# A table copy spread over a long kernel: which stages its 128 pieces are issued in

## The chip, the core and the metric

The kernel runs on one core of one Trainium2 chip. The metric is the device time of one execution in microseconds. The kernel before took 3210.14 us as the median of three runs (3208.05 to 3211.75).

## What is computed

A first block (retention, then forgetting attention) and a second block (stick-breaking attention, a gated delta rule, gates, a merge, and a layer of retrieved experts) on 512 tokens of width 1024, all in float32. The end of the second block matters here, because it says what the copied tables are for:

```python
def peer_ffn(h, w_q, keys1, keys2, u_tab, v_tab):
    ...
    expert = e1 * PEER_N_KEYS + e2          # 16 of 16384 experts for each token and head
    ...
        u = u_tab[eb]
        act = jax.nn.gelu(jnp.einsum('td,ted->te', hb, u), approximate=False)
        v = v_tab[eb]
        return jnp.einsum('te,ted->td', gb * act, v)
```

The two tables, `peer_u` and `peer_v`, have 16384 rows of 4 KB each. The kernel copies both into one table in DRAM, `joined_rows`, with rows of 8 KB, so that one gather brings the u row and the v row of an expert. The delta rule's reference is a recurrence over chunks of 64 tokens:

```python
        v_new = v_i - jnp.einsum('bhcd,bhde->bhce', kcd_i, state)
        o = (jnp.einsum('bhcd,bhde->bhce', q_i * jnp.exp(g_i)[..., None], state)
             + jnp.einsum('bhij,bhje->bhie', a_i, v_new))
```

## The kernel before, in words

The kernel is a row of stages. Each stage is a block in which every engine has its own program; at the end of a block all engines meet at a barrier. The stages in order, with their place in the profiled execution: modulation and first projection (0 to 334 us), retention (335 to 400), its output projection (400 to 475), second projection (505 to 729), forgetting attention (to 850), its output projection (to 900), projection of the stick-breaking attention (to 1065), stick-breaking attention (to 1131), **the third projection**, `delta_inputs` (1131 to 1338), **the delta rule**, `delta_rule` (1338 to 1557), **the gates' projection**, `gates` (1557 to 1659), merge (to 1815), and the experts, `peer` (to 3209).

A projection runs over chunks of 512 columns. The weights of a chunk come as two halves of 1 MB, `weights_raw0` and `weights_raw1`, loaded by SyncE (L208). ScalarE makes the high part of a half (L225), VectorE the low part (L230), and TensorE then runs 48 matmuls of 128x512 on that half (L288), 96 on a chunk. SyncE may load the next chunk's half as soon as VectorE has split the last one (the semaphore `w_split`). The last load of a projection is the first chunk of the next one.

The copy of the tables is cut into 128 pieces of 256 rows, 1 MB each, from DRAM to DRAM. `join_rows` (L201) issues the next piece or pieces, u and v by turns, and stops at 128. It has no data of its own to wait for, so it is called beside work of each stage: behind a weight load in the projections, and behind a wait for a step of another engine in the attentions and the delta rule. The pieces, the weight loads and every other transfer of SyncE are issued by one engine in program order. Only `peer` waits for all 128 pieces (L3083).

SyncE's program in the delta rule has three loops. The first waits for each of the 8 heads' products (`products_full`), the second for each of the 14 levels of the inversion (`cs_ready`), and the third for new values of the recurrence (`vn_full`), which has 32 steps, 4 chunks by 8 heads. In the third loop the kernel before issues a piece at every fourth step.

At the start of `gates`, SyncE loads `gdn_gw`, then the two halves of chunk 1 (chunk 0 was loaded by the third projection), then `zg` from `z_away` (2 MB, L2570) and `osb` from `o_away` (2 MB, L2571), which two stages before were put away in DRAM. VectorE's program there is fixed by hand:

```python
                    split_next(low, 0)
                    ...
                    for t in range(TT):
                        ...
                        if t == 0:
                            dve.wait_ge(z_back, 16)
                        ...
                    for c in range(1, n):
                        split_second(low, c)
```

So VectorE splits the first half of chunk 1, then works through four tiles of `obuf` with a wait for `zg` in the first one (L2617), and only then splits the second half of chunk 1. The numbers of lines are those of the kernel before; the changed kernel has one line more from L1027 on.

Of the kernel before, what the change touches and what calls it, by code (L numbers as in the profile page):

```python
# [45 lines left out]
D = 1024  # L46
TT = S // P
# [97 lines left out]
def build(nc, a, out):  # L145
# [45 lines left out]
    def columns(w, col0=0):  # L191

        view = w.rearrange("(kt p) n -> p kt n", p=P)
        return lambda c, h: view[:, h * KH:(h + 1) * KH, bass.ds(c * CW + col0, CW)]

    def join_rows(sp, pieces=1):

        for piece in range(state["joined"], min(state["joined"] + pieces, JOIN_PIECES)):
            rows = slice(piece // 2 * JOIN_ROWS, (piece // 2 + 1) * JOIN_ROWS)
            table = a["peer_v_2" if piece % 2 else "peer_u_2"][0]  # L200
            sp.dma_start(joined[rows, piece % 2 * D:(piece % 2 + 1) * D], table[rows, :]).then_inc(rows_joined, 16)  # L201
            state["joined"] = piece + 1

    def load(sp, src, c, g, join=True):

        for h in range(2):
            sp.wait_ge(w_split[h], g + 1)
            sp.dma_start(raw[h][:, :, :], src(c, h)).then_inc(w_loaded[h], 16)  # L208
            if join:
                join_rows(sp)  # L210
# [417 lines left out]
    def retention(mod, gate_row, then, right):  # L628
        n = (2 * D + 2 * RET_DV) // CW
# [7 lines left out]
        with ExitStack() as st:  # L637
# [8 lines left out]
            with ExitStack() as st2:  # L646
# [40 lines left out]
                g0 = state["g"]  # L687
# [326 lines left out]
            with ExitStack() as st2:  # L1014
# [6 lines left out]
                with nc.Block() as block:  # L1021
                    @block.sync
                    def _(sp):
                        for h in range(RET_HEADS):
                            if h >= 2:
                                sp.wait_ge(s_read, TT * (h - 1))
                            sp.dma_start(dec[:, h % 2, :], a["decay"][:, h, :]).then_inc(dec_loaded[h % 2], 16)  # L1027

                    @block.tensor
# [890 lines left out]
    def delta_inputs(parts, qkv, sc, sig, osb, o_away, z_away, then):  # L1920


        n = 4 * D // CW
        QKV = 3 * D // CW
        NT = 3 * GDN_HEADS
        w_in = a["w_in_2"][0]
        with ExitStack() as st:
# [16 lines left out]
            g0 = state["g"]  # L1944
# [12 lines left out]
            with nc.Block() as block:  # L1957
                @block.sync
                def _(sp):
                    sp.dma_start(cw_rows[:, :], a["gdn_conv_w_2"][0].rearrange("i (n p) -> (i n) p", p=P)  # L1960
                                 ).then_inc(cw_loaded, 16)
                    sp.dma_start(wba[:, :, :], w_in.rearrange("(kt p) n -> p kt n", p=P)
                                 [:, :, 7 * D:7 * D + 2 * GDN_HEADS]).then_inc(wba_loaded, 16)
                    sp.dma_start(row[:, 0, :], a["gdn_a_log_2"][0].partition_broadcast(P)).then_inc(r1, 16)
                    sp.dma_start(row[:, 1, :], a["gdn_dt_bias_2"][0].partition_broadcast(P)).then_inc(r2, 16)
                    for c in range(1, n):
                        load(sp, columns(w_in, 3 * D), c, g0 + c)
                    load(sp, then, 0, g0 + n)
                    sp.dma_start(o_away, osb[:, :, :]).then_inc(o_put, 16)
                    sp.wait_ge(z_kept, 2 * TT)  # L1970
                    sp.dma_start(z_away, zg[:, :, :]).then_inc(z_put, 16)
                    sp.wait_ge(o_put, 16)
# [207 lines left out]
    def delta_rule(qkv, sc, sig, osb, z_put):  # L2180


        H, LV, HG = GDN_HEADS, 7, 4
# [10 lines left out]
        with ExitStack() as st:  # L2194
# [21 lines left out]
            def nth(g, lv, i):  # L2216

                return (g * LV + lv) * HG + i + 1
# [5 lines left out]
            with nc.Block() as block:  # L2224
                @block.sync
                def _(sp):
                    sp.dma_start(masks[:, :, :], a["inv_masks"]).then_inc(masks_loaded, 16)
                    for h in range(H):
                        sp.wait_ge(products_full, h + 1)
                        join_rows(sp)  # L2230
                    for g in range(NG):
                        for lv in range(LV):
                            sp.wait_ge(cs_ready, nth(g, lv, HG - 1))
                            join_rows(sp)
                    for n in range(0, TT * H, 4):
                        sp.wait_ge(vn_full, n + 1)
                        join_rows(sp)
                    sp.wait_ge(z_put, 16)
# [922 lines left out]
```

## Time and profile before

| what | value |
|---|---|
| median of 3 runs | 3210.14 us (3208.05 to 3211.75) |
| the profiled execution's own time | 3211.26 us |
| its span, from the first to the last instruction | 3209.5 us |
| mean granted TensorE clock | 0.945 of 2.4 GHz |
| TensorE matmul busy | 2814.2 us (88%), 10832 matmuls |
| VectorE busy | 1870.0 us (58%) |
| ScalarE, GpSimd busy | 904.4 us (28%), 736.2 us (23%) |
| moved by DMA | 840.80 MB, mean 262 GB/s |
| of it by SyncE's queue, q1 | 301.98 MB, 27.5% of the 16 engines' span |
| pieces of the copy | 128, of 1024.0 KB, 7.2 and 7.3 us to landing (median) |

Times are microseconds from the first instruction. A busy share says how long an engine worked and not whether anyone waited for it; what a stage waits for is read from its waits. The page's chain of work that ended last begins only at 1815.8 us, with the experts' projection, so it says nothing of the stages that are changed. "To landing" is the time from the start of SyncE's issue of a transfer to its last byte.

### The profile page before, as it was taken

How to read it: one execution, taken by the hardware profiler on the slowest of the kernel's cores; microseconds unless marked ns; L12 is line 12 of the kernel's file. 1: busy time of each engine (PE TensorE's matmuls, PEld its weight loads, DVE VectorE, ACT ScalarE, POOL GpSimd, SP SyncE). 2: the span in 40 equal slices, each digit the busy share in tenths (PEclk: the TensorE clock that was granted, in tenths of full speed). 3: DMA queues.
4: the chain of work that ended last, by engine and by line, in shares of the span. 5: the costliest groups of instructions: out<-in, count | busy, mean ns of one | idle time of the engine just before them, and what ended most of it. 6: DMA issues, size and time to landing. Idle time of an engine off the chain costs nothing. (4 is left out here: it accounts for less than half of the span.)

```text
span 3209.5 us, 29828 instructions
## 1 busy us (share of the span) xinstructions
PE 2814.2 (88%) x10832; PEld 1863.1 (58%) x10832; DVE 1870.0 (58%) x3587; ACT 904.4 (28%) x1684; POOL 736.2 (23%) x724
## 2 busy tenths in 40 slices
PE   6999999999899989999999998877887677777877
PEld 5888587766677667889877773332333233333333
DVE  4772445343643556455624379777777777777554
ACT  2122223343345736432422332111111111111111
POOL 0000200000110414254000124333433333333431
PEclk7999999999999999999999998998989898988999
DMA  6474064521444574543833359999999999999997
GB/s 231 146 251 178 30 237 145 183 105 40 158 157 184 158 234 160 203 145 106 267 141 105 125 205 412 422 422 422 422 422 422 422 412 422 422 422 396 423 422 298
DMA packets 189867, 840.80 MB, mean 262 GB/s; under 512 B 17044, under 2 KB 19348, under 8 KB 123287
## 3 DMA queue, kind: packets, MB, share of 16 engines
q0 software_dynamic: 73728, 536.90, 40.3%
q1 hardware_dynamic: 115992, 301.98, 27.5%
q8 instruction: 86, 1.41, 0.2%
q14 instruction: 61, 0.50, 0.0%
HBM read 828.34 MB, written 144.71 MB: 303 GB/s over the span
## 5 line engine op out<-in xcount | busy, mean ns | idle before, releaser
L230 DVE TENSOR_TENSOR weights_low<-weights_raw,weights_high 128x2048 fp32r<-128x2048 f32 x108 | 250.4, 2319 | 426.8 <-ACT weights_high L225 417.0
L288 PE MATMUL proj_banks<-h_low,weights_high 128*128 128x512 f32 x896 | 358.0, 400 | 32.8 <-DVE weights_low L230 13.8
L225 ACT CAST weights_high<-weights_raw 128x2048 fp32r<-128x2048 f32 x108 | 205.9, 1907 | 608.6 <-PE proj_banks L288 587.1
L288 PE MATMUL proj_banks<-h_high,weights_high 128*128 128x512 f32 x896 | 352.7, 394 | 0.0
L288 PE MATMUL proj_banks<-h_high,weights_low 128*128 128x512 f32 x896 | 352.5, 393 | 0.0
L2874 PE MATMUL work_banks<-rows_over_parts,sig 128*128 128x512 f32 x512 | 262.8, 672 | 78.8 <-ACT sig L3057 78.8
L2874 PE MATMUL work_banks<-rows_over_split,sig 128*128 128x512 f32 x512 | 251.8, 638 | 80.0 <-ACT sig L3057 80.0
L3076 ACT ACTIVATE coef<-dots 128x4 f32<-128x4 f32 x127 | 26.1, 205 | 813.1 <-DVE dots L2961 805.2
L2874 PEld LDWEIGHTS work_banks<-rows_over_parts,sig 128*128 128x128 f32 x512 | 107.7, 216 | 233.4 <-issue 130.3
L3057 ACT ACTIVATE sig<-shape_consts,coef 128x128 f32<-128x128 f32 x512 | 163.6, 390 | 245.7 <-DVE coef L2978 245.7
L2874 PEld LDWEIGHTS work_banks<-rows_over_split,sig 128*128 128x128 f32 x512 | 102.0, 204 | 224.9 <-issue 120.5
L2961 DVE CUSTOM_DVE_ANT_0 proj_banks<-rows_over_parts,work_banks 128x1024 f32<-128x1024 f32 x128 | 156.9, 1231 | 104.7 <-DMA rows_over_parts<-joined_rows,eidx 104.6
L288 PEld LDWEIGHTS proj_banks<-h_low,weights_high 128*128 128x128 f32 x896 | 170.6, 190 | 71.4 <-issue 22.0
L2961 DVE CUSTOM_DVE_ANT_0 proj_banks<-rows_over_split,work_banks 128x1024 f32<-128x1024 f32 x128 | 156.4, 1236 | 89.1 <-DMA rows_over_split<-joined_rows,eidx 88.8
L2874 PE MATMUL work_banks<-weights_raw,sig 128*128 128x512 f32 x256 | 143.7, 714 | 58.7 <-ACT sig L3057 58.7
L288 PEld LDWEIGHTS proj_banks<-h_high,weights_low 128*128 128x128 f32 x896 | 170.8, 191 | 37.0 <-issue 1.9
L288 PEld LDWEIGHTS proj_banks<-h_high,weights_high 128*128 128x128 f32 x896 | 170.4, 190 | 36.3
L2874 PE MATMUL work_banks<-u_rows_first,sig 128*128 128x512 f32 x256 | 133.7, 671 | 64.3 <-ACT sig L3057 35.2
L288 PE MATMUL proj_banks<-weights_high,h_low 128*128 128x512 f32 x448 | 177.2, 395 | 0.0
L288 PE MATMUL proj_banks<-weights_high,h_high 128*128 128x512 f32 x448 | 174.4, 389 | 0.0
L288 PE MATMUL proj_banks<-weights_low,h_high 128*128 128x512 f32 x448 | 174.3, 389 | 0.0
L2752 POOL DMA_INDIRECT rows_over_parts<-joined_rows,eidx x128 | 122.8, 959 | 218.3 <-PE work_banks L2874 207.5
(499 smaller groups left out, 5273.4 us busy)
## 6 DMA issues: line engine op xcount, KB each, us to landing
joined_rows<-in_peer_u_dram SPq DMA_DIRECT2D x64, 1024.0 KB, 7.2
joined_rows<-in_peer_v_dram SPq DMA_DIRECT2D x64, 1024.0 KB, 7.3
weights_raw<-in_w_in_dram SPq DMA_DIRECT2D x36, 1024.0 KB, 5.0
weights_raw<-in_ret_w_in_dram SPq DMA_DIRECT2D x24, 1024.0 KB, 5.2
ret_gate<-in_mod_w_dram SPq DMA_DIRECT2D x20, 1024.0 KB, 8.9
weights_raw<-in_fox_w_in_dram SPq DMA_DIRECT2D x16, 1024.0 KB, 5.5
weights_raw<-in_ret_w_out_dram SPq DMA_DIRECT2D x8, 1024.0 KB, 5.8
weights_raw<-in_peer_w_q_dram SPq DMA_DIRECT2D x8, 1024.0 KB, 5.3
```

Source lines behind the costliest of these rows:

```text
L225: nc.scalar.copy(whi[h][:, :, :], raw[h][:, :, :]).then_inc(high_ready[h], 1)
L230: nc.vector.tensor_tensor(wlo[h][:, :, :], raw[h][:, :, :], whi[h][:, :, :].bitcast(F32), ALU.subtract).then_inc(w_split[h], 1)
L288: last = nc.tensor.matmul(out_tile, lhs, rhs, start=(start and j == 0), stop=(stop and j == 2))
L2752: return nc.gpsimd.indirect_dma_start(out=to, out_offset=None, in_=joined, in_offset=bass.IndirectOffsetOnAxis(ap=eidx[:, t, k:k + 1].bitc ...
L2874: last = nc.tensor.matmul(pa[:, half, :], diag[:, g % SETS, e, :], v_row(g % SETS, e)[:, half * CW:(half + 1) * CW], start=(g == 0 and e = ...
L2961: nc.vector.tensor_tensor_reduce(out=trash[:, e % 2, :], in0=u_row(g % SETS, e), in1=hp, scale=1.0, scalar=0.0, op0=ALU.mult, op1=ALU.add, ...
L3057: nc.scalar.activation(diag[:, n_of % SETS, e, :], ident, ACT.Copy, scale=coef[:, n_of % SETS, e:e + 1]).then_inc(diag_ready, 1)
L3076: nc.scalar.activation(coef[:, g % SETS, :], dots[:, g % SETS, :], ACT.Gelu).then_inc(gelu_done, 1)
```

## The change

The number of pieces by stage, counted from SyncE's program before and after: retention 0 and 2; third projection 16 and 6; delta rule 30 and 46, of which the products 8 and 16, the levels 14 and 14, the recurrence 8 and 16; gates 8 and 0. The stages between retention and the third projection keep their numbers. The sum is 128 in both.

```diff
                         for h in range(RET_HEADS):
                             if h >= 2:
                                 sp.wait_ge(s_read, TT * (h - 1))
+                                join_rows(sp)
                             sp.dma_start(dec[:, h % 2, :], a["decay"][:, h, :]).then_inc(dec_loaded[h % 2], 16)
...
                     for c in range(1, n):
-                        load(sp, columns(w_in, 3 * D), c, g0 + c)
-                    load(sp, then, 0, g0 + n)
+                        load(sp, columns(w_in, 3 * D), c, g0 + c, join=c < 4)
+                    load(sp, then, 0, g0 + n, join=False)
...
                     for h in range(H):
                         sp.wait_ge(products_full, h + 1)
-                        join_rows(sp)
+                        join_rows(sp, 2)
...
-                    for n in range(0, TT * H, 4):
+                    for n in range(0, TT * H, 2):
                         sp.wait_ge(vn_full, n + 1)
                         join_rows(sp)
                     sp.wait_ge(z_put, 16)
```

In `gates` nothing is edited; `join_rows` finds no piece left there.

SyncE, retention's transfers, the kernel before, then the changed one (`decay` are the four heads' decay tables, L1022 and L1021 the block's bounds).

```order
 L1022 UNCONDITIONAL_BRANCH
-L1027 DMA decay<-in_decay_dram 128x512 x4
+L1028 DMA decay<-in_decay_dram 128x512 x2
+L201 DMA joined_rows<-in_peer_u_dram 256x1024
+L1028 DMA decay<-in_decay_dram 128x512
+L201 DMA joined_rows<-in_peer_v_dram 256x1024
+L1028 DMA decay<-in_decay_dram 128x512
 L1021 UNCONDITIONAL_BRANCH
```

The decay tables of heads 2 and 3 each stand behind a piece now.

SyncE, from the barrier that ends the delta rule to the third weight load of the gates, the kernel before (L2224 ends the delta rule, L2564 opens `gates`; `gdn_qkv` here is `zg`, and `o_sb` is `osb`).

```order
L2224 UNCONDITIONAL_BRANCH
L2564 UNCONDITIONAL_BRANCH
L2566 DMA gdn_gw<-in_gdn_out_norm_w_dram 128x128
L208 DMA weights_raw<-in_w_in_dram 128x4x512
L201 DMA joined_rows<-in_peer_u_dram 256x1024
L208 DMA weights_raw<-in_w_in_dram 128x4x512
L201 DMA joined_rows<-in_peer_v_dram 256x1024
L2570 DMA gdn_qkv<-z_away 128x4096
L2571 DMA o_sb<-o_away 128x4096
L208 DMA weights_raw<-in_w_in_dram 128x4x512
```

The same place in the changed kernel.

```order
L2225 UNCONDITIONAL_BRANCH
L2565 UNCONDITIONAL_BRANCH
L2567 DMA gdn_gw<-in_gdn_out_norm_w_dram 128x128
L208 DMA weights_raw<-in_w_in_dram 128x4x512 x2
L2571 DMA gdn_qkv<-z_away 128x4096
L2572 DMA o_sb<-o_away 128x4096
L208 DMA weights_raw<-in_w_in_dram 128x4x512 x4
```

The two pieces ahead of `gdn_qkv<-z_away` are gone, and six behind it; eight more stand ahead of the barrier, in the recurrence.

## Rows read from the trace of the kernel before

**Rows 1.** By stretch: length, PE, PEld, DVE, ACT, POOL busy; clock, DMA share, GB/s.
```profile
1131.00:1330.00 199.00, 190.79 (x802) 148.26 (x803) 114.91 (x126) 102.82 (x124) 49.18 (x33) 0.98 0.57 197
1330.00:1640.00 310.00, 288.59 (x2111) 268.86 (x2110) 158.31 (x283) 96.62 (x216) 88.84 (x80) 0.98 0.54 176
```

**Rows 2.** TensorE's longest waits, 1131 to 1330 us, then 1330 to 1640 us.
```profile
PE work_banks L2010 <- DMA conv_rows<-in_gdn_conv_w_dram: 6.0, 1, 6.0
...
PE work_banks L2332 <- POOL d_cs L2270: 7.0, 7, 2.6
PE proj_banks L288 <- DVE weights_low L230: 4.7, 1, 4.7
```

**Rows 3.** Timeline of VectorE, 1570 to 1597 us: start, duration, [idle before].
```profile
1570.55 2.29 DVE L230 TENSOR_TENSOR weights_low<-weights_raw,weights_high 128x2048 fp32r<-128x2048 f32 x1 [4.46 <-ACT weights_high L225]
...
1580.56 1.23 DVE L2617 TENSOR_TENSOR gdn_qkv<-gdn_qkv 128x1024 f32<-128x1024 f32 x1 [4.94 <-DMA gdn_qkv<-z_away]
...
1592.66 4.49 DVE L230 TENSOR_TENSOR weights_low<-weights_raw,weights_high 128x2048 fp32r<-128x2048 f32 x2
```

**Rows 4.** Timeline of TensorE, the matmul behind the longest wait in `gates`.
```profile
1595.01 0.50 PE L288 MATMUL proj_banks<-h_low,weights_high 128*128 128x512 f32 x1 [4.73 <-DVE weights_low L230]
```

**Rows 5.** Timeline of SyncE, the recurrence and the start of `gates`.
```profile
1524.82 0.49 SPq L201 DMA_DIRECT2D joined_rows<-in_peer_u_dram  x1
...
1553.56 0.49 SPq L201 DMA_DIRECT2D joined_rows<-in_peer_v_dram  x1
...
1557.55 0.43 SPq L208 DMA_DIRECT2D weights_raw<-in_w_in_dram  x1
...
1562.68 0.63 SPq L2570 DMA_DIRECT2D gdn_qkv<-z_away  x1
```

**Rows 6.** Time to landing of three transfers, issued at 1524.82, 1553.56, 1562.68 us.
```profile
joined_rows<-in_peer_u_dram SPq DMA_DIRECT2D x1, 1024.0 KB, 7.0
...
joined_rows<-in_peer_v_dram SPq DMA_DIRECT2D x1, 1024.0 KB, 6.8
...
gdn_qkv<-z_away SPq DMA_DIRECT2D x1, 2048.0 KB, 17.8
```

**Rows 7.** Timeline of SyncE, end of stick-breaking attention, start of the third projection.
```profile
1130.66 0.49 SPq L201 DMA_DIRECT2D joined_rows<-in_peer_v_dram  x1
...
1132.67 13.13 SPq L1964 DMA_DIRECT2D gdn_rows<-in_gdn_a_log_dram  x1
```

**Rows 8.** Time to landing of the two pieces issued at 1117.50 and 1130.66 us.
```profile
joined_rows<-in_peer_u_dram SPq DMA_DIRECT2D x1, 1024.0 KB, 12.4
...
joined_rows<-in_peer_v_dram SPq DMA_DIRECT2D x1, 1024.0 KB, 18.2
```

**Rows 9.** Engines by stretch: stick-breaking's end, recurrence, first chunk of `gates`, after the wait.
```profile
1117.00:1149.00 32.00, 24.72 (x100) 17.29 (x98) 10.96 (x16) 9.69 (x13) 3.37 (x6) 0.99 1.00 253
...
1525.00:1557.00 32.00, 30.95 (x270) 30.37 (x270) 23.26 (x81) 14.41 (x56) 0.00 (x0) 1.00 0.86 243
...
1557.00:1579.00 22.00, 21.63 (x95) 17.94 (x96) 11.90 (x9) 12.46 (x12) 0.00 (x0) 1.00 0.99 335
...
1595.00:1598.00 3.00, 3.00 (x8) 2.36 (x9) 2.15 (x1) 0.00 (x0) 0.00 (x0) 0.58 0.63 193
```

**Rows 10.** Timeline of SyncE in the delta rule: first piece and eighth.
```profile
1347.63 0.51 SPq L201 DMA_DIRECT2D joined_rows<-in_peer_u_dram  x1
...
1383.44 0.49 SPq L201 DMA_DIRECT2D joined_rows<-in_peer_v_dram  x1
```

**Rows 11.** Retention: decay's issues and landing (median); VectorE's first use of head 2's.
```profile
335.55 9.60 SPq L1027 DMA_DIRECT2D decay<-in_decay_dram  x4
...
decay<-in_decay_dram SPq DMA_DIRECT2D x4, 256.0 KB, 3.3
...
355.35 0.69 DVE L1082 TENSOR_TENSOR ret_st<-proj_banks,decay 128x512 f32<-128x512 f32 x1
```

**Rows 12.** GB/s of all DMA in 40 equal slices of the span, from the page.
```profile
GB/s 231 146 251 178 30 237 145 183 105 40 158 157 184 158 234 160 203 145 106 267 141 105 125 205 412 422 422 422 422 422 422 422 412 422 422 422 396 423 422 298
```

## The prediction

> **What bounds the kernel now.** I read the engines by stretch first [rows 1]. In the two stretches that hold all the changed stages but retention, TensorE is busy 190.79 of 199 us and 288.59 of 310 us, at a granted clock of 0.98, while the DMA engines are busy 0.57 and 0.54 of the time. So these stages are TensorE's, and the copy of the tables runs beside them. A change of its pieces can give back only what TensorE waits for a transfer, and can cost whatever it makes TensorE wait. The waits of TensorE come second [rows 2]. The longest in the third projection is 6.0 us, for `conv_rows`. In the delta rule and the gates there are 7.0 us in seven waits for GpSimd's `d_cs`, which no transfer touches, and one wait of 4.7 us for VectorE's `weights_low`. The timeline of VectorE says what stands behind this last one [rows 3, 4]: VectorE split the first half of chunk 1 at 1570.55, then stood 4.94 us for the landing of `zg` from `z_away` (L2617 starts at 1580.56), worked through its four tiles, and split the second half at 1592.66. TensorE, which had run out at 1590.3, went on at 1595.01. The landing of `zg` is thus on the path that sets the end, and it is a transfer that stands in SyncE's queue behind the pieces.
>
> Third come SyncE's timeline and the landings [rows 5, 6]. The first piece of the recurrence is issued at 1524.82 and lands at 1531.8 (7.0 later); the eighth is issued at 1553.56 and lands at 1560.4 (6.8 later). `zg` is issued at 1562.68 and lands at 1580.5 (17.8 later). A transfer that takes 17.8 us for 2 MB is waiting in a line: in the first 22 us of `gates` the DMA engines are busy 0.99 of the time [rows 9].
>
> **What a piece costs the queue.** The price is read where the pieces come faster than they are done, at the end of the stick-breaking attention. The piece issued at 1117.50 lands 12.4 us later, at 1129.9; five pieces further, the one issued at 1130.66 lands 18.2 us later, at 1148.9 [rows 7, 8]. That is 19.0 us for 5 pieces, 3.8 us each. Two other stretches bound it. From 1117 to 1149 us the engines are busy 1.00 at 253 GB/s: 1.049 MB by 253 GB/s is 4.15 us. In the recurrence they are busy 0.86 at 243 GB/s, which full would be 283 GB/s, 3.7 us [rows 9]. I take 3.8, the direct reading, and keep 3.7 and 4.15.
>
> **The recurrence, 8 pieces to 16: the term that decides.** From 1524.82 to 1557 us there are 32 us. Eight pieces of 3.8 us are 30 us of work and just fit; sixteen are 61 us and do not. In the changed kernel a piece is issued at every second step, about every 2 us, so the queue never runs dry: the first lands at 1531.8 as before, the sixteenth 15 x 3.8 = 57.0 us later, at 1588.8. Nothing in the delta rule waits for a piece, but all that SyncE issues behind them does. In the kernel before, `zg` lands 1580.5 - 1560.4 = 20.1 us after the last piece of the recurrence, and two pieces of `gates` lie between them, which are gone: 20.1 - 7.6 = 12.5 us. So `zg` lands at 1588.8 + 12.5 = 1601.3. From its landing to TensorE's restart VectorE needs 1595.0 - 1580.5 = 14.5 us, none of it changed: TensorE gets the second half of chunk 1 at 1615.8, where it had it at 1595.0. **+20.8 us.** With 3.7 us a piece it is 1531.8 + 55.5 + 12.7 + 14.5 = 1614.5, +19.5; with 4.15 us it is 1531.8 + 62.3 + 11.8 + 14.5 = 1620.4, +25.4.
>
> The waits inside that stretch do not add to it. TensorE runs 96 matmuls on chunk 0, 95 of them in 22 us [rows 9], so it is done at 1579.2. The first half of chunk 1 lands some 4 us behind the last piece, about 1592.6, and needs ScalarE's and VectorE's split behind it, some 4 us more: TensorE stands from 1579.2 to about 1597, does its 48 matmuls until 1608, and stands again until 1615.8. In all 26 us of waiting take the place of 4.7 us. What TensorE does later cannot fill them, since its program is in order and every later chunk is a full one.
>
> TensorE's clock: after the wait of 4.73 us the granted clock is 0.58 of 2.4 GHz from 1595 to 1598 us [rows 9], that is mostly the lower level, 1.2 GHz. The kernel before pays this at that restart, and the changed one pays it at the same restart; its further fall before 1597 slows matmuls that end ahead of the second wait. I add nothing, and keep 3 us as the upper end.
>
> **A full queue and the barrier.** With sixteen pieces issued by 1555.4 and seven landed, nine would be in flight. The trace never has more than five, and with five pieces and two small loads in flight SyncE stood 13.13 us in one issue [rows 7]. So SyncE may stand in the recurrence too, issue its last piece only when some ten have landed (1531.8 + 9 x 3.8 = 1566.0), and reach the barrier 9 us late, with all engines behind it. This costs nothing more: the queue stays full all the while, so `zg` still lands at 1601.3, and chunk 0, started at 1566, ends at 1588, ahead of 1597. It would cost from a barrier later than 1575 us.
>
> **The products, 8 pieces to 16.** Two pieces, 7.6 us of work, every 5.1 us (1347.63 to 1383.44 for seven steps) [rows 10]. The sixteen end at 1347.63 + 5.6 + 57 = 1410. The eight more are 30 us of work; from 1330 to 1640 us the DMA engines are busy 0.54 [rows 1], so 143 us of them stand free, nearly all in the levels that follow, whose pieces keep their number. SyncE may stand, but no engine waits for it before the recurrence. 0 us; no end above it, since the masks are loaded ahead of the pieces as before.
>
> **The third projection, 16 pieces to 6.** The kept ones are those of its first chunks; the wait of 6.0 us for `conv_rows` comes from the pieces of the stage before, which stay [rows 2, 7]. Behind it no wait of TensorE is for a weight, so ten pieces less give 0 us.
>
> **The gates, 8 pieces to none.** The two ahead of `zg` are counted above. The other six stand behind it, in stretches in which TensorE waits for nothing: 0 us.
>
> **Retention, 0 pieces to 2.** Each decay table of heads 2 and 3 now lands a piece later: 3.3 us become some 7 [rows 11]. SyncE issues the four between 335.55 and 345.15, so the one of head 2 lands by 350 or 351 even with a piece ahead of it; VectorE first uses it at 355.35. 0 us, with 4 us (one piece) as the upper end if it were late.
>
> **The sum.** 20.8 us on the profiled execution's own 3211.26 us (its span is 3209.5) is 3232.1. That execution lay 1.1 us over the median of the runs, so the forecast is 3231 us. Ends for this case: 3210.1 + 19.5 - 3.8 = 3225.8, the 3.8 for one piece that the reading of the chain may be off, and 3210.1 + 25.4 + 3 = 3238.5.
>
> **The rivals.**
>
> *A deep queue runs faster than my price; no change.* The experts' gathers move 422 GB/s [rows 12], against 253 for the pieces. If sixteen pieces in line moved at that rate, one would take 2.5 us: the sixteenth would land at 1531.8 + 37.5 = 1569.3, `zg` 12.5 later at 1581.8, and TensorE would restart at 1596.3, +1.3 us: 3211. Against it speaks that at 1117 to 1149 us the queue is already five deep and the engines 1.00 busy at 253 GB/s; a piece writes DRAM as well as it reads it, a gather does not. 7%. The Trainium skill's page "DMA: Bandwidth & Descriptors", section Bandwidth, gives 341 GB/s for a transfer of 1 MB and 425 GB/s for 16 MB (DRAM to SBUF), so a larger amount in one go should come near the higher rate; by that the price would be this rival's 2.5 us and the sum 3211. The trace's 422 GB/s agrees for gathers, its 253 GB/s for the copy does not, and I go by the latter.
>
> *The line in front of `zg` is not the pieces; faster.* If `zg` did not queue behind pieces of earlier blocks but shared the engines with them, clearing `gates` of two pieces ahead of it and six behind would bring it before VectorE needs it: the 4.7 us wait and about 2 us of the slow clock behind it go, 3210.1 - 6.7 = 3203.5. Against it: `zg` took 17.8 us, and the pieces at the end of the stick-breaking attention land later and later as more are ahead of them (12.4, then 18.2 us). 4%.
>
> *The barrier decides; slower still.* If SyncE is let on only when the queue has nearly drained, at 1588 us, TensorE starts chunk 0 there instead of at 1557.4, restarts on the second half of chunk 1 not before 1588 + 33 = 1621, and VectorE's four tiles, with the loads issued late too, come at about 1588 + 38: `zg` at 1601 + 4, plus 14.5. That is 3240 to 3245. It decides from a barrier later than 1575. For it: the 13.13 us in one issue; against it: at that time five pieces were in flight without SyncE standing on any of them. 7%.
>
> *The copy is not what is moved by these edits.* Its 128 pieces are all there and SyncE's program shows them moved, so I give this nothing.
>
> **Chances.** Forecast 80%, no change by a faster queue 7%, faster 4%, slower still 7%; the last 2% go to a small gain or none by a mixture of the first rival and a milder price. A measurement of this kernel can tell about 0.2%, 6.4 us, from no change. The forecast and the barrier are slower by more than that: 0.87. Same: 0.08. Faster: 0.05 by the second rival. The range of 8 in 10 has to hold the forecast's 3226 to 3238.5 and some of both neighbours: 3220 to 3240.
>
> **What would show it.** Of each step: TensorE waits in `gates` of some 26 us in all (with the barrier's share), two of them at the starts of the halves of chunk 1; L2617's wait for `gdn_qkv<-z_away` as the last to end, near 1601 us; that transfer's time to landing over 30 us; the DMA engines at 0.95 or more from 1525 to 1600 us. Right for the rest: stages up to 1524 us and from the second half of chunk 1 on as long as before to within 1 us, and VectorE's first use of head 2's decay at 355.35. Wrong: `zg` landed before 1590 us, or a stall in retention or in the products.

## The result, and the profile after

The changed kernel took 3226.56 us (median of 6 runs, 3223.33 to 3235.10) where the kernel before took 3207.53 us in the same comparison (6 runs, 3202.69 to 3211.75). The ratio is 1.0063, 95% interval 1.0052 to 1.0073: about 20 us slower, at ends of 17 and 23. Forecast were 3231 us, which is 20.8 us over the 3210.1 it started from.

The profiled execution took 3226.10 us, span 3224.3 us. Where [rows 2] showed one wait of 4.7 us for `weights_low` behind a transfer, TensorE's waits from 1330 to 1660 us now begin with the barrier that ends the delta rule (columns: engine, line, waited for, us in total, times, longest):

```profile
PE proj_banks L288 <- PEq L2225: 14.5, 1, 14.5
PE work_banks L2333 <- POOL d_cs L2271: 7.1, 7, 2.6
PE proj_banks L288 <- ACT sig L2651: 6.0, 2, 4.7
...
PE proj_banks L288 <- DVE weights_low L230: 2.5, 1, 2.5
```

Two of the same waits in the kernel before, beside the 4.7 us of [rows 2]:

```profile
PE proj_banks L288 <- ACT sig L2650: 1.3, 1, 1.3
PE proj_banks L288 <- PEq L2224: 0.8, 1, 0.8
```

The barrier is 14.5 us, the first half of chunk 1 4.7 (the longer of the two waits put down to `sig`), and its second half 2.5; the other wait for `sig`, 1.3, comes at a later chunk and is in the kernel before too. Together 23.0 us in place of 0.8 + 1.3 + 4.7 = 6.8. The wait for the first half is put down to `sig` because ScalarE's program has the sigmoids of chunk 0, which free TensorE's banks, behind its split of that half: the half landed at 1585.6, and TensorE went on at 1591.2. The seven waits for GpSimd's `d_cs` are what they were, 7.1 against 7.0. SyncE's timeline of the changed kernel shows what holds the barrier (start, duration of the issue, engine, line):

```profile
1516.48 0.49 SPq L201 DMA_DIRECT2D joined_rows<-in_peer_u_dram  x1
...
1532.49 0.49 SPq L201 DMA_DIRECT2D joined_rows<-in_peer_u_dram  x1
1534.72 2.10 SPq L201 DMA_DIRECT2D joined_rows<-in_peer_v_dram  x1
1536.95 3.78 SPq L201 DMA_DIRECT2D joined_rows<-in_peer_u_dram  x1
...
1557.73 4.12 SPq L201 DMA_DIRECT2D joined_rows<-in_peer_v_dram  x1
1562.49 4.74 SPq L2567 DMA_DIRECT2D gdn_gw<-in_gdn_out_norm_w_dram  x1
1567.29 8.55 SPq L208 DMA_DIRECT2D weights_raw<-in_w_in_dram  x2
1575.88 3.92 SPq L2571 DMA_DIRECT2D gdn_qkv<-z_away  x1
```

Up to the ninth piece an issue takes 0.49 us, the tenth takes 2.10. From the eleventh on an issue takes 3.6 to 4.7 us, about the time of one piece, and SyncE has given up its sixteenth at 1561.9; the barrier opens at 1562.5. The landings of the first and the sixteenth piece and of `zg`, issued at 1516.48, 1557.73 and 1575.88 us (last number: us to landing), answer to [rows 6]:

```profile
joined_rows<-in_peer_u_dram SPq DMA_DIRECT2D x1, 1024.0 KB, 8.2
...
joined_rows<-in_peer_v_dram SPq DMA_DIRECT2D x1, 1024.0 KB, 25.0
...
gdn_qkv<-z_away SPq DMA_DIRECT2D x1, 2048.0 KB, 17.3
```

The sixteenth lands at 1582.7, `zg` at 1593.2. VectorE's timeline in the gates, with its waits in brackets, answers to [rows 3]:

```profile
1587.55 2.29 DVE L230 TENSOR_TENSOR weights_low<-weights_raw,weights_high 128x2048 fp32r<-128x2048 f32 x1 [16.15 <-ACT weights_high L225]
...
1593.27 1.23 DVE L2618 TENSOR_TENSOR gdn_qkv<-gdn_qkv 128x1024 f32<-128x1024 f32 x1 [0.65 <-DMA gdn_qkv<-z_away]
...
1605.38 4.48 DVE L230 TENSOR_TENSOR weights_low<-weights_raw,weights_high 128x2048 fp32r<-128x2048 f32 x2
```

Absolute times do not compare directly, since the changed kernel's profiled execution is 8.3 us ahead when the recurrence begins (1516.48 against 1524.82). This lead is no gain of the change. It consists of 3.8 us before retention, where the two programs are the same, 4.2 us from there to the third projection, and 0.3 us behind. The kernel of the first experiment below has the program of the kernel before up to the recurrence and begins retention at 331.96 us in place of 335.55, so the same program varies by 3.6 us ahead of retention. From retention's first transfer to the issue of `conv_rows` the kernel before takes 796.3 us and the changed one 792.0; the profiles of the seven kernels that have retention's two pieces and the same program behind them up to there range from 791.2 to 796.9, so the second part is variation as well. So each profile is measured from its own first piece of the recurrence:

| from the first piece of the recurrence, us | before | changed |
|---|---|---|
| barrier open, `gates` begins | 32.4 | 46.0 |
| `zg` landed | 55.7 | 76.7 |
| VectorE splits the second half of chunk 1 | 67.8 | 88.9 |
| the experts' stage begins (its first load) | 290.8 | 312.1 |

The split is 21.1 us later and the experts 21.3 us later. What is lost up to the experts is lost by the split, and nothing is given back behind it. (From the first piece to the end of the span it is 23.1 us; the last 1.8 lie in the experts' stage, and no run shows whether they belong to the change.)

TensorE restarts on the second half of chunk 1 at 1607.71, 91.2 us after the first piece, where the kernel before has 70.2 [rows 4]: 21.0 us later. Only 16.2 of them are waits (23.0 less 6.8). The rest is the same matmuls taking longer: between the first piece and that restart TensorE is busy 63.85 us at a mean granted clock of 1.00 in the kernel before, and 68.75 us at 0.87 in the changed one, because it starts again twice at the lower clock, after the barrier and after the wait for the first half. These 4.9 us do not lengthen the path through `zg`; they take the place of waiting.

### The profile page after: what moved, and what is told of

It reads as the page before. It is cut to its first block and busy times, and to the rows that moved or that the text cites. A ratio compares the mean times of both kernels' runs of the same rounds, so it can differ in the third digit from the quotient of the medians.

```text
span 3224.3 us, 29828 instructions
## 1 busy us (share of the span) xinstructions
PE 2817.8 (87%) x10832; PEld 1863.6 (58%) x10832; DVE 1870.6 (58%) x3587; ACT 904.0 (28%) x1684; POOL 737.8 (23%) x724
## 5 line engine op out<-in xcount | busy, mean ns | idle before, releaser
L288 PE MATMUL proj_banks<-h_low,weights_high 128*128 128x512 f32 x896 | 360.3, 402 | 48.9 <-PEq L2225 14.5
L2875 PE MATMUL work_banks<-rows_over_split,sig 128*128 128x512 f32 x512 | 267.1, 671 | 77.4 <-ACT sig L3058 77.4
L2875 PE MATMUL work_banks<-weights_raw,sig 128*128 128x512 f32 x256 | 135.8, 680 | 59.0 <-ACT sig L3058 59.0
```

The source lines that it names most:

```text
L288: last = nc.tensor.matmul(out_tile, lhs, rhs, start=(start and j == 0), stop=(stop and j == 2))
L2875: last = nc.tensor.matmul(pa[:, half, :], diag[:, g % SETS, e, :], v_row(g % SETS, e)[:, half * CW:(half + 1) * CW], start=(g == 0 and e = ...
```

## The experiments

All kernels were compared with runs of the kernel before on the same chip. "The queue theory" is the forecast's: the recurrence's pieces hold up the loads of the gates.

**1. The recurrence alone.** The kernel before with one line changed.

```diff
-                    for n in range(0, TT * H, 4):
+                    for n in range(0, TT * H, 2):
```

> The kernel before with one edit: a piece at every second step of the recurrence (16 in place of 8), so that none is left for the gates. Third projection (16 pieces), products (8) and retention (0) as before. Queue theory (zg stands in line behind the recurrence's pieces): the whole slowdown is here, 20 us over before, 3227 to 3229 where before has 3207.5, and zg lands about 77 us after the recurrence's first piece. Rival, the other edits carry part of it (doubled products, retention, the emptied third projection): less than 15 us over before.

Measured: ratio 1.0075 (1.0052 to 1.0099), 24 us slower. The expected 20 us lie inside the interval, the rival's 15 us and less do not. The profile repeats the changed kernel's: barrier wait 15.2 us, the second half's split 89.7 us after the first piece at 1521.20 (changed kernel 88.9). `zg` landed at 1598.7, 77.5 us after it.

```profile
PE proj_banks L288 <- PEq L2224: 15.2, 1, 15.2
...
1610.88 4.49 DVE L230 TENSOR_TENSOR weights_low<-weights_raw,weights_high 128x2048 fp32r<-128x2048 f32 x2
```

**2. All but the recurrence.** The changed kernel with that line put back; the gates have their 8 pieces again.

```diff
-                    for n in range(0, TT * H, 2):
+                    for n in range(0, TT * H, 4):
```

> The changed kernel with the recurrence back at a piece at every fourth step (8), the other 8 fall to the gates as before; retention 2, third projection 6, products 16 stay changed. Queue theory: all the slowdown is gone, within 3 us of the kernel before. Rival, the other edits cost: 5 us or more over before. Rival, the other edits gave something that the recurrence hid (the profile of the changed kernel is 8.3 us ahead of the one before when the recurrence begins): 5 to 8 us under before.

Measured: 3204.99 us against 3209.08, ratio 0.9992 (0.9982 to 1.0002). No difference that can be told from none: the interval is 6 us faster to 1 us slower. The rival of 5 us or more over before falls; that of 5 to 8 us under touches the interval's edge and is not supported. Together, retention's two pieces, ten fewer in the third projection and eight more in the products cost nothing; this run does not part them from each other. The split comes 67.5 us after the first piece at 1518.29 (before 67.8):

```profile
1585.81 4.48 DVE L230 TENSOR_TENSOR weights_low<-weights_raw,weights_high 128x2048 fp32r<-128x2048 f32 x2
```

**3. The same line, the barrier on time.** The changed kernel with the recurrence at 8 and 8 pieces at the head of the gates' program.

```diff
-                    for n in range(0, TT * H, 2):
+                    for n in range(0, TT * H, 4):
...
+                    join_rows(sp, 8)
                     sp.dma_start(gw[:, :], a["gdn_out_norm_w_2"][0].partition_broadcast(P)).then_inc(gw_loaded, 16)
```

> The changed kernel with 8 of the recurrence's 16 pieces moved over the barrier: SyncE issues them at once at the start of the gates, ahead of all loads. SyncE reaches the barrier on time, the queue holds the same pieces ahead of zg. Queue theory: the barrier comes about 13 us earlier than in the changed kernel and nothing is won by it, 19 to 23 us over before. Barrier theory (the 13.5 us by which all engines leave the delta rule late are the loss): 5 to 9 us over before.

Measured: ratio 1.0090 (1.0071 to 1.0109), 29 us slower. TensorE's waits from 1330 to 1660 us in this kernel:

```profile
PE proj_banks L288 <- ACT sig L2652: 24.0, 2, 22.7
PE proj_banks L288 <- DVE weights_low L230: 2.5, 1, 2.5
PE proj_banks L288 <- PEq L2225: 0.8, 1, 0.8
```

The wait at the barrier is 0.8 us, and the time is not won: the wait for the first half of chunk 1 takes it all. The barrier theory (5 to 9 us) is out. The kernel is at least not faster than the changed one: the eight pieces start later, and the split comes 91.5 us after the first piece, 2.5 us over the changed kernel's 88.9. The measured 29 us are beyond the 19 to 23 expected; 2.5 us of that are explained so, the rest is not. The interval is 23 to 35 us, and the profiled execution is the fastest of the four: in it the experts' stage begins 314.6 us after the first piece, 23.8 us over before.

**4. A longer line.** The changed kernel with 24 pieces in the recurrence, and the products at 8.

```diff
-                        join_rows(sp, 2)
+                        join_rows(sp)
...
-                    for n in range(0, TT * H, 2):
+                    for n in range(0, TT * H, 4):
                         sp.wait_ge(vn_full, n + 1)
-                        join_rows(sp)
+                        join_rows(sp, 3)
```

> The changed kernel with 24 pieces in the recurrence (three at every fourth step), and the products at 8 as before. Queue theory: 8 pieces more in the line, 8 x 3.87 = 31 us over the changed kernel, 51 us over before, 3258. Rival, the line's price falls as it gets deeper: under 20 us over the changed kernel. Rival, from some depth the barrier costs on its own account (all engines held till the last piece is issued, then the loads): 40 us or more over the changed kernel.

Measured: 3255.76 us, ratio 1.0149 (1.0125 to 1.0173), 48 us slower (40 to 56 by the interval, from two runs); by the ratios 28 us over the changed kernel. In the profile the split comes 116.4 us after the first piece, 27.5 us over the changed kernel's 88.9. TensorE's waits in the stretch:

```profile
PE proj_banks L288 <- PEq L2225: 44.1, 1, 44.1
PE proj_banks L288 <- DVE weights_low L230: 5.4, 1, 5.4
PE proj_banks L288 <- ACT sig L2651: 2.0, 1, 2.0
```

Eight pieces more, 27.5 us: 3.4 us a piece and not 3.87. The loss grows with the line, but its price falls a little. Both rivals (under 20 us, 40 us or more) miss it. The barrier opens 43 us later than in the kernel before, and TensorE still waits 2.0 us behind it for the first half of chunk 1. While all engines stand at the barrier the queue moves more than in the recurrence (columns: stretch, PE, PEld, DVE, ACT, POOL busy, clock, DMA share, GB/s):

```profile
1525.00:1537.00 12.00, 12.00 (x110) 12.00 (x109) 9.60 (x33) 5.60 (x22) 0.00 (x0) 1.00 1.03 245
...
1562.00:1572.00 10.00, 0.00 (x0) 0.00 (x0) 0.00 (x0) 0.00 (x0) 0.00 (x0) 0.50 1.00 312
```

245 GB/s with the engines at work, 312 with none, at about the same busy share. Whether the engines' standing still is the reason stays open, because the changed kernel reaches 280 GB/s in its recurrence with TensorE busy 10.95 of 12 us:

```profile
1537.00:1549.00 12.00, 10.95 (x94) 10.38 (x92) 8.10 (x29) 5.43 (x22) 0.00 (x0) 1.00 1.02 280
```

**5. The pieces in another queue.** The changed kernel with the recurrence's 16 pieces issued by GpSimd, at the same steps (the experts wait for both semaphores).

```diff
-                    for n in range(0, TT * H, 2):
-                        sp.wait_ge(vn_full, n + 1)
-                        join_rows(sp)
...
+                    for n in range(0, TT * H, 2):
+                        pool.wait_ge(vn_full, n + 1)
+                        join_rows(nc.gpsimd, 1, pool_joined)
```

> The changed kernel with the same 16 pieces of the recurrence, at the same steps, issued by GpSimd, which stands idle there, in place of SyncE. The DMA engines have the same bytes to move, but SyncE's queue holds none of these pieces. If the line is SyncE's queue alone: SyncE reaches the barrier on time, the first half of chunk 1 and zg share the engines with the pieces that are left and land some 10 us earlier than in the changed kernel, 8 to 14 us over before. If the line is the DMA engines' (their work done in the order of issue whatever queue it comes by): as the changed kernel, 18 to 22 us over before. If the queue alone matters and the weight loads win outright: within 3 us of before.

Measured: ratio 1.0084 (1.0069 to 1.0098), 27 us slower. Whether the loads can get past the pieces it does not say, because the barrier moved. GpSimd's issues are short, and yet no engine passes the barrier for 35 us:

```profile
1549.86 0.55 POOL L202 DMA_DIRECT2D joined_rows<-in_peer_v_dram  x1 [0.79 <-PE work_banks L2375]
...
PE proj_banks L289 <- PEq L2226: 34.8, 1, 34.8
```

The last piece lands 35.1 us after its issue, at 1585.0, and SyncE issues `gdn_gw` at 1585.86. The barrier thus opened within 1 us of that landing, and I read it as a wait for GpSimd's own transfers at the end of the block, which SyncE's do not cause: in the changed kernel it opened 20 us ahead of the last piece's landing (1562.5 and 1582.7). The gates' loads had not been issued by then, and the line and the barrier add up. This is the mechanism of the forecast's third rival in a kernel that the change is not, and at 27 us over before it is less than the 30 to 35 us that the rival was given (3240 to 3245).

One thing it does show: sixteen pieces through GpSimd's queue landed from 1528.1 to 1585.0, 3.79 us each, against 3.87 through SyncE's. The price of a piece does not come from SyncE's queue.

**6. The loads in another queue.** The changed kernel with the gates' first loads issued by ScalarE.

```diff
-                    sp.dma_start(gw[:, :], a["gdn_out_norm_w_2"][0].partition_broadcast(P)).then_inc(gw_loaded, 16)
                     for c in range(1, n):
-                        load(sp, columns(a["w_in_2"][0], 7 * D + 2 * H), c, g0 + c)
+                        if c > 1:
+                            load(sp, columns(a["w_in_2"][0], 7 * D + 2 * H), c, g0 + c)
                         if c == 1:
-                            sp.dma_start(zg, z_away).then_inc(z_back, 16)
...
+                    act.wait_ge(w_split[0], g0 + 2)
+                    act.dma_start(raw[0][:, :, :], columns(a["w_in_2"][0], 7 * D + 2 * H)(1, 0)
+                                  ).then_inc(w_loaded[0], 16)
+                    act.dma_start(gw[:, :], a["gdn_out_norm_w_2"][0].partition_broadcast(P)).then_inc(gw_loaded, 16)
+                    act.dma_start(zg, z_away).then_inc(z_back, 16)
                     split_second(high, 0)
...
+                    act.wait_ge(w_split[1], g0 + 2)
+                    act.dma_start(raw[1][:, :, :], columns(a["w_in_2"][0], 7 * D + 2 * H)(1, 1)
+                                  ).then_inc(w_loaded[1], 16)
```

> The changed kernel with the gates' first loads (first half of chunk 1, gdn_gw, zg, and behind VectorE's split the second half) issued by ScalarE's own queue; all pieces stay in SyncE's queue at the same steps, so the barrier stays 13.5 us late. The loads stand behind no piece in their own queue, but about five pieces are still to be moved by the same 16 engines. If the line is SyncE's queue: the loads share the engines with the pieces, the first half lands some 6 to 8 us behind the barrier and zg 18 to 20 us behind it, TensorE runs chunk 1 without a wait, and only the late barrier is left of the loss: 7 to 11 us over before, 10 to 13 under the changed kernel. If the line is the engines', whatever queue a transfer comes by: first half and zg land as in the changed kernel (23 and 31 us behind the barrier), 18 to 24 us over before.

Measured: 3221.2 us against 3210.3, ratio 1.0038 (1.0027 to 1.0048), 12 us slower, which is 8 us less than the changed kernel. The median lies between the two expectations, and the interval (9 to 15 us) reaches into the first, 7 to 11. Its profiled execution (3226.9 us) is one of the two slowest of ten and does not show the gain, the split coming 88.2 us after the first piece against 88.9, so where the 8 us are won is not shown:

```profile
PE proj_banks L288 <- PEq L2225: 15.9, 1, 15.9
PE proj_banks L288 <- DVE weights_low L230: 8.3, 1, 8.3
...
1594.89 1.23 DVE L2617 TENSOR_TENSOR gdn_qkv<-gdn_qkv 128x1024 f32<-128x1024 f32 x1 [2.77 <-DMA gdn_qkv<-z_away]
```

The first half of chunk 1 landed 18.1 us after the barrier in place of 23, and TensorE no longer waits for it. But `zg` landed 28.6 us after the barrier in place of 30.7, and VectorE waits 2.77 us for it. A queue of one's own does not put a load ahead of the pieces; from 1560 to 1600 us ScalarE's queue took 29.6% of the engines and SyncE's, with the pieces and `o_away`, 69.1%:

```profile
q1 hardware_dynamic: 2188, 9.29, 69.1%
q10 hardware_dynamic: 1332, 4.24, 29.6%
```

So the loads wait in part for SyncE's queue and in part for the shared engines, and how much of the 20 us is which this run does not settle.

**7. The two pieces ahead of `zg`.** The kernel before with these two moved to retention.

```diff
                                 sp.wait_ge(s_read, TT * (h - 1))
+                                join_rows(sp)
...
                     for c in range(1, n):
-                        load(sp, columns(a["w_in_2"][0], 7 * D + 2 * H), c, g0 + c)
+                        load(sp, columns(a["w_in_2"][0], 7 * D + 2 * H), c, g0 + c, join=c > 1)
```

> The kernel before with the two pieces that stand ahead of zg in the gates moved to retention, where the changed kernel has its two. Recurrence 8 pieces, the other six of the gates as before. Queue theory: zg lands 7.6 us earlier than in the kernel before, ahead of VectorE's need for it; the waits of 4.9 us (VectorE) and 4.7 us (TensorE) go, and the slow clock behind them: 5 to 7 us under before. Rival, another wait ends there 1 or 2 us later (the first half of chunk 1, or TensorE's own end of chunk 1): 0 to 3 us under before.

Measured: 3199.63 us against 3205.89, ratio 0.9980 (0.9971 to 0.9988), 6.4 us faster. `zg` landed 11.9 us after its issue in place of 17.8 [rows 6], VectorE's L2618 starts without a wait, and TensorE has no wait for `weights_low` in the stretch:

```profile
1568.31 1.23 DVE L2618 TENSOR_TENSOR gdn_qkv<-gdn_qkv 128x1024 f32<-128x1024 f32 x1
...
PE proj_banks L288 <- DVE sb_branch_in_low L365: 4.4, 1, 4.4
PE proj_banks L288 <- ACT sig L2651: 1.3, 1, 1.3
```

The wait of 4.4 us belongs to the merge and is there in the kernel before too. It is the same queue, read the other way: with two pieces less in line `zg` lands 49.0 us after the first piece in place of 55.7, which is 6.7 us earlier where 7.6 were expected; the 4.7 us wait is gone, and from 1582 to 1588 us, in the second half of chunk 1, the granted clock is 1.00 where [rows 9] has 0.58.

**8. The last pieces of the stick-breaking attention.** The kernel before with four of them moved to the last four levels of the inversion.

```diff
                             sp.wait_ge(o_full, h + 1)
-                            join_rows(sp)
+                            join_rows(sp, 1 if h < 4 else 0)
...
                             sp.wait_ge(cs_ready, nth(g, lv, HG - 1))
-                            join_rows(sp)
+                            join_rows(sp, 2 if g and lv >= 3 else 1)
```

> The kernel before with four pieces of the last heads of the stick-breaking attention moved to the last four levels of the delta rule's inversion (two pieces a level there). Queue theory: conv_rows no longer waits behind five pieces, TensorE's 6.0 us wait and most of the slow clock behind it go: 6 to 10 us under before. Rival, w_ba or SyncE's stand of 13 us takes its place: 0 to 3 us under.

Measured: 3198.59 us against 3205.89, ratio 0.9978 (0.9969 to 0.9987), 7 us faster. `conv_rows` lands 3.0 us after its issue where it took 17.3, SyncE's issue behind it takes 0.57 us where it took 13.13 [rows 7], and TensorE's wait of 6.0 us [rows 2] is no longer among its waits:

```profile
1125.02 0.57 SPq L1964 DMA_DIRECT2D gdn_rows<-in_gdn_a_log_dram  x1
...
PE proj_banks L288 <- PEq L1752: 1.2, 1, 1.2
PE work_banks L2019 <- DVE sig L2047: 0.8, 1, 0.8
```

**9. The copy where the queue has room.** The kernel before with 12 pieces in the stick-breaking attention, 28 in the levels, 6 in the recurrence and none in the gates.

```diff
                             sp.wait_ge(o_full, h + 1)
-                            join_rows(sp)
+                            join_rows(sp, 1 if h < 4 else 0)
...
                             sp.wait_ge(cs_ready, nth(g, lv, HG - 1))
-                            join_rows(sp)
-                    for n in range(0, TT * H, 4):
+                            join_rows(sp, 2)
+                    for n in range(0, TT * H - 8, 4):
```

> The kernel before with its pieces where the queue has room: two at each of the 14 levels (28 in place of 14), stick-breaking attention 12 in place of 16, recurrence 6 in place of 8, gates none in place of 8; the third projection and the products as before. Queue theory: the two gains above together, 12 to 16 us under before, 3193 where before has 3209; the levels' 28 pieces cost nothing (7.7 us of work each 10 us). Rival, the levels' pieces fill the queue into the recurrence, and zg is late again: no gain, or slower.

Measured: 3194.04 us (3192.06 to 3196.74) against 3205.89, ratio 0.9960 (0.9947 to 0.9973), 13 us faster than the kernel before and some 33 us faster than the changed one. The levels take 28 pieces, and TensorE waits for no transfer there, only 2.2 us for GpSimd's `d_cs`:

```profile
1389.00:1500.00 111.00, 108.75 (x965) 107.85 (x965) 55.99 (x84) 23.45 (x40) 56.21 (x47) 1.00 0.89 232
...
1547.54 4.34 SPq L208 DMA_DIRECT2D weights_raw<-in_w_in_dram  x2
1551.92 0.53 SPq L2570 DMA_DIRECT2D gdn_qkv<-z_away  x1
...
1565.67 1.23 DVE L2617 TENSOR_TENSOR gdn_qkv<-gdn_qkv 128x1024 f32<-128x1024 f32 x1
```

From 1389 to 1500 us the DMA engines are busy 0.89 of the time and TensorE 108.75 of 111 us; the loads of the gates find a short line, and L2617 does not wait for `zg`. The gain is about the sum of experiments 7 and 8, 6.4 and 7 us.

## Why the prediction was right, and where its steps were off

*The kernel is TensorE's, and pieces cost only through the transfers behind them.* Shown by experiment 2: ten pieces moved between three stages, no difference.

*The recurrence decides, +20.8 us.* Shown by experiment 1, with that one line and 24 us (17 to 32 by the interval), and by the profile of the changed kernel, +21.1 us at VectorE's split. The terms of the sum were off in both directions, and that they cancelled to 0.2 us is luck:

- The price of a piece: 3.8 us forecast; 58.0 us for 15 pieces measured, 3.87. It was not one price: 4.1 us each up to the ninth piece, which landed at 1557.4, and 3.6 behind it.
- The first piece lands after 8.2 us and not 7.0 as before. The second is issued 1.7 us behind it, in place of 3.1.
- From the last piece to `zg`: 12.5 us forecast, 10.5 measured (1582.7 to 1593.2). In the stretch from which the 12.5 were read the DMA engines were busy all the time, too (share 1.02 from 1560.4 to 1580.5 us). The two pieces in it were priced at 7.6 us, and experiment 7, which takes out just these two, makes it 6.7 and leaves 13.4 from the last piece to `zg`. Why the same loads take 2.9 us less behind sixteen pieces is open.
- `zg` landed 76.7 us after the first piece; forecast were 76.5 (1601.3 - 1524.8).

*`zg` is the landing that ends last.* True by 0.65 us only. VectorE reached it at 1592.6 because the first half of chunk 1 had itself landed only at 1585.6 and been split until 1589.8. The forecast had that half ready 4 us behind its landing, which came out (4.2 us; TensorE went on 5.6 us behind the landing), but did not say that VectorE comes from there to its wait for `zg` only just before the landing. In the experiments with a long line in SyncE's queue that wait is 0.63 to 0.66 us as well (1, 3, 4). By these times, moving `zg` ahead of the weights alone would have gained next to nothing (an estimate; no run tried it), which the forecast's chain would not have told.

*The waits, 26 us, and the clock, nothing.* 21.7 us were measured (14.5, 4.7 and 2.5), and most of them stand at the barrier. Against the kernel before, which waits 0.8 us at the barrier and 4.7 for the second half, the waits grew by 16.2 us where 21 had been forecast. The difference of some 5 us is TensorE's longer busy time, 4.9 us, at the lower clock. That the slow clock adds nothing to the sum was right, since it ends ahead of the second wait; that it would leave the waits their size was not.

*The barrier.* The direction was right, the sizes were not. SyncE stood from its tenth piece on and opened the barrier 13.6 us late (46.0 against 32.4 us after the first piece), where 9 had been worked out. Ten pieces had landed when it gave up the sixteenth, as forecast, but the tenth landed 44.0 us after the first issue in place of 41.2 and the barrier opened 2.0 us behind it. At the issue of the tenth piece, 1534.72, with the first landed at 1524.7 and one each 3.87 us, six were in flight ahead of it. That the lateness costs nothing of its own was the step that decided against the third rival: experiment 3 confirms it, since with the barrier on time the kernel is not faster. From which lateness it would cost was given as a barrier later than 1575 us, 18 us late, for this line; no experiment isolates this. With the longer line of experiment 4 even 43 us late leave TensorE a wait for the first half. Experiment 5 speaks for a cost when the loads are not yet in the line: there the experts begin 320.1 us after the first piece, 8.0 us over the changed kernel, at the same price of a piece.

*`zg`'s time to landing over 30 us.* Missed: 17.3 us, 0.5 less than before. This sign contradicted the forecast's own paragraph on the full queue. When SyncE itself stands, the issue is late (1575.88), and the transfer spends its time in front of the queue and not in it. The time to landing is no measure of a line that is longer than the queue holds. The other sign, DMA engines busy 0.95 or more from 1525 to 1600 us, came true with 0.98.

*The other stages, 0 us each.* Right in their sum (experiment 2) and by the waits. VectorE's first use of head 2's decay came 20.1 us after retention's first transfer in place of 19.8; TensorE's wait for `conv_rows` stayed (5.8 us for 6.0); the products made SyncE stand up to 5.05 us in an issue and no engine wait. The forecast asked that all stages up to 1524 us be as long as before to within 1 us. They were 8.3 us shorter in the profile, and this is variation of runs, as said above; one profiled execution cannot give this sign.

*The rivals.* The faster queue is out by the 3.87 us a piece. This is also how the Trainium skill's page "DMA: Bandwidth & Descriptors" (section Bandwidth) has to be read here: its 425 GB/s for large transfers are DRAM to SBUF, and a line of sixteen DRAM-to-DRAM pieces moved 15 x 1.049 MB in 58.0 us, 271 GB/s. The loads from DRAM to SBUF behind them moved 408 GB/s (1583 to 1595 us). The second rival, that `zg` does not stand behind the pieces, is out by experiments 1, 4 and 7. The third, the barrier, is out by experiment 3.

## What to carry to other kernels

Work that "has nothing to wait for" still takes a place in a queue, and its price is paid by the first load behind it that someone needs. Before spreading such pieces, work out for each stage their rate against what the queue does in that time (here 3.9 us a piece, issued 2 us apart, for 32 us), then ask which load comes next and what stands on it. The room is where an engine-bound stage needs no transfers for long, not where a loop happens to have many steps; and a stage's last microseconds before a load that is waited for should be kept empty.

## What the runs showed of the hardware that was not expected

- SyncE goes on issuing 1 MB DRAM-to-DRAM copies in 0.49 us each until six or seven are in flight, then each issue takes about as long as one copy (3.6 to 4.7 us in the changed kernel's recurrence); a barrier behind it waits for the issue (1561.9 us) and not for the landing (1582.7).
- A block whose DRAM copies were issued by GpSimd did not pass its barrier until the last had landed, 35.1 us after its issue (one run); with SyncE's the barrier passed with six still under way. GpSimd's own issues took 0.55 us each with up to ten in flight.
- Loads issued by ScalarE's queue while SyncE's still held pieces got 29.6% of the engines against 69.1% (1560 to 1600 us), and the first 1 MB of them took 18.1 us.
- The copy's rate in a full line was 245 GB/s while the recurrence ran and 312 GB/s while every engine stood, both at a DMA share of 1.0; through GpSimd's queue 247 and 299 to 307. The reason is open.
